# Normalising the attention output instead of the probabilities, with one convolution tap moved into the attention stage

## Chip, cores and metric

The kernel runs on one core of a Trainium2 chip. The metric is device time in microseconds for one launch; the median of three runs before the change is 2514.59 us.

## What is computed

One inference step of a two-layer streaming encoder on 592 frames: 16 meta tokens and 512 prompt frames of one stream, and 64 frames of another. Everything is float32. The part that the change touches is attention: 16 query heads of width 64 in two groups (one group `v` for each of two key/value heads), in 10 chunks of 64 queries, each against at most 192 keys, and a learned sink in the denominator.

```
def sink_softmax(s, sink):
    m = jnp.maximum(jnp.max(s, axis=-1, keepdims=True), sink)
    e = jnp.exp(s - m)
    return e / (jnp.sum(e, axis=-1, keepdims=True) + jnp.exp(sink - m))
...
    p = sink_softmax(s, sink)
    o = jnp.einsum('nbhgqk,nbkhd->nbqhgd', p.astype(v.dtype), vb)
...
...
    glu = cf_a * jax.nn.sigmoid(cf_gate)
    cf_conv, new_cf = causal_dwconv(glu, cf_hist, p['cf_conv_w'])
```

Around it a layer has the projection of 1024 to the query, key, value, convolution and gate parts, three output maps, a merge, and a ConvFFN of width 2816.

## The kernel before

Activations lie channel-major: 8 tiles of 128 channels by 592 frames. A weight panel is 1024 x 128. The big products are made of three single-pass products each (high x high, high x low, low x high halves of the numbers): `panel` (L473) does 8 slices of 6 matmuls of 296 columns. For each panel ScalarE makes the high half (`step`, L735) and VectorE the low half (`step`, L986). The matmuls of attention are plain float32.

The kernel is written engine by engine, in an order fixed by hand. Semaphores carry the dependencies: `pe.wait_ge(x, n)` waits until counter `x` has reached `n`, and everything behind it on the same engine waits too. A layer goes: panels of the gated linear unit (GLU), keys, queries and values, then the attention stage, then the gate panel of the attention branch and its output map, and the rest.

**The 31-tap convolution** runs on VectorE alone, beside the panels: one instruction per tap and channel tile over 622 frames. The first `TAPS_GLU` taps of each tile are done in the GLU stage (`first_taps`, L1019 and L1022), the others later in pairs of tiles (`taps`, L1034: one call is two instructions, for tap `k` and group `g` of tiles). In the attention stage `attention_taps` says which calls are made in which chunk.

**Attention** is pipelined over chunks. TensorE in `attention(n)`: `scores(n,0)` (L552, 4 matmuls of 128 x 128 by the keys), `values(n-2,1)`, `turn(n-1,0)`, `scores(n,1)`, `values(n-1,0)`, `turn(n-1,1)`. The second number is the group. `turn` (L567, L569) transposes the probabilities, four blocks of 128 x 128 and four of 128 x 64, into two PSUM banks. `values` (L585) has the values as stationary operand, 64 columns wide, and streams 256 columns of transposed probabilities; its two halves write PSUM partitions 0 to 63 and 64 to 127, and keys beyond 128 need a second round. A float32 matmul appears in the profile as two instructions, so `values` of a full chunk is x8 and `scores` x8; a transpose is one.

ScalarE per chunk and group: `copy_first` (L844) takes the first transposed bank to SBUF, `exps` (L830, L833) does the exponentials with their sums (five activations, four of them with a read of the sum), `outputs_hi` (L852) makes the high half of the output.

VectorE in `attention(n)`: `denominators(n-1,0)` (L1226, L1228, and L1231, which multiplies the 128 x 4 x 192 probabilities by the inverse denominators), `maxima(n,0)` (L1204, L1209, L1211), `denominators(n-1,1)`, `outputs_lo(n-2,1)` (L1239), `copy_rest(n-1,0)` (L1220), taps, `maxima(n,1)`, `outputs_lo(n-1,0)`, `copy_rest(n-1,1)`, taps. `turn` waits for L1231 (`pn_done`). I call VectorE's instructions of one `attention(n)` its block n.

`attention_end` interleaves the last chunks with the gate panel: `gate_part(k0, k1)` is slices k0 to k1 of it. GpSimd stages the queries (L407, L408).

## Time and profile before

| | us |
|---|---|
| runs | 2513.51, 2514.59, 2515.70 |
| median | 2514.59 |
| the profiled execution, its whole time | 2515.7 |
| its span in the profile | 2514.5 |
| TensorE busy | 2430.3 (97%) |
| VectorE busy | 1660.3 (66%) |
| ScalarE busy | 863.1 (34%) |

The busy time of TensorE is modelled from pipelined matmuls, so a stretch that is 100% busy can hold more or less work; where it is not 100%, TensorE waited. The attention stages are at about 196 to 297 us (layer 0) and 1435 to 1538 us (layer 1), some 8% of the span.

### The profile page before, as it was taken

What the parts mean: (1) busy time and instruction counts of PE and PEld (TensorE: products, weight loads), DVE (VectorE), ACT (ScalarE), POOL (GpSimd) and SP (SyncE); (2) the same over time, 40 slices, a digit from 0 to 9 for tenths busy, and PEclk for the clock granted to TensorE, in tenths of its full rate; (3) what the DMA queues carried; (4) which work ended last, traced back from release to release, by engine and by line L of the source; (5) the groups of instructions that cost most, each with busy time, mean ns of one, the idle gap of its engine ahead of it and who ended that gap; (6) DMA issues with size and microseconds to landing.
All of it is one profiled execution on the core that took longest, in us unless ns stands there. A gap on an engine that the chain in (4) does not pass through costs nothing.

```text
span 2514.5 us, 46470 instructions
## 1 busy us (share of the span) xinstructions
PE 2430.3 (97%) x17474; PEld 2377.4 (95%) x17474; DVE 1660.3 (66%) x2466; ACT 863.1 (34%) x1616; POOL 122.8 (5%) x207
## 2 busy tenths in 40 slices
PE   7997999999999999999999989999999999999997
PEld 7995799999999999999989968999999999999996
DVE  8889777775535663645788896777664357546366
ACT  4224522223523432423432253222244234334243
POOL 0023100000000000000000320000000000000000
PEclk9998999999999999999999989999999999999998
DMA  4220122222232222222232201222222322222222
GB/s 177 83 94 19 27 83 82 77 84 76 87 101 94 76 84 76 84 75 84 94 113 83 85 1 51 81 79 83 76 81 91 106 74 91 76 84 75 84 78 104
DMA packets 57620, 204.35 MB, mean 81 GB/s; under 512 B 8334, under 2 KB 8398, under 8 KB 57262
## 3 DMA queue, kind: packets, MB, share of 16 engines
q1 hardware_dynamic: 52560, 190.03, 22.8%
q0 software_dynamic: 4960, 12.94, 1.8%
q8 instruction: 68, 1.11, 0.2%
q14 instruction: 32, 0.26, 0.0%
HBM read 193.14 MB, written 8.50 MB: 80 GB/s over the span
## 4 chain that ended last, share of the span: by engine, by line
PE 91%; DVE 5%; issue 2%; ACT 1%; DMA 0%; POOL 0%; DVEq 0%; ACTq 0%; SPq 0%; POOLq 0%
PE ps L473 82%; PE ps L502 5%; DVE cf_acc L1034 1%; PE ps L552 1%; PE ps L585 1%; PE ps L567 1%; DVE score_max L1204 1%; DVE w_lo L986 0%; PE ps L513 0%; ACT w_hi L735 0%; PE ps L569 0%; DMA scratch<-scratch 0%; DVE scratch L1220 0%; DVE xn_lo L1084 0%; DVE scratch L1000 0%
## 5 line engine op out<-in xcount | busy, mean ns | idle before, releaser
L473 PE MATMUL ps<-xn_hi,w_hi 128*128 128x296 f32 x3584 | 784.5, 300 | 2.8 <-DVE w_lo L986 2.6
L986 DVE TENSOR_TENSOR w_lo<-raw,w_hi 128x1024 fp32r<-128x1024 f32 x350 | 429.2, 1226 | 541.0 <-ACT w_hi L735 540.3
L735 ACT ACTIVATE w_hi<-raw 128x1024 fp32r<-128x1024 f32 x348 | 369.0, 1060 | 1204.6 <-PE ps L473 1134.9
L473 PE MATMUL ps<-xn_hi,w_lo 128*128 128x296 f32 x3584 | 779.9, 299 | 0.0
L473 PE MATMUL ps<-xn_lo,w_hi 128*128 128x296 f32 x3584 | 778.6, 299 | 0.0
L473 PEld LDWEIGHTS ps<-xn_hi,w_hi 128*128 128x128 f32 x3584 | 582.9, 189 | 4.5 <-DVE w_lo L986 2.9
L473 PEld LDWEIGHTS ps<-xn_lo,w_hi 128*128 128x128 f32 x3584 | 584.8, 189 | 0.0
L473 PEld LDWEIGHTS ps<-xn_hi,w_lo 128*128 128x128 f32 x3584 | 580.1, 188 | 0.0
L473 PE MATMUL ps<-branch_hi,w_hi 128*128 128x296 f32 x1296 | 284.7, 301 | 0.3
L1034 DVE SCALAR_TENSOR_TENSOR cf_acc<-glu,vec,cf_acc 128x622 f32<-128x622 f32 x352 | 283.2, 865 | 0.0
L473 PE MATMUL ps<-branch_hi,w_lo 128*128 128x296 f32 x1296 | 281.9, 299 | 0.0
L473 PE MATMUL ps<-branch_lo,w_hi 128*128 128x296 f32 x1296 | 281.5, 298 | 0.0
L473 PEld LDWEIGHTS ps<-branch_hi,w_hi 128*128 128x128 f32 x1296 | 210.7, 188 | 2.3 <-DVE w_lo L986 1.7
L473 PEld LDWEIGHTS ps<-branch_lo,w_hi 128*128 128x128 f32 x1296 | 211.3, 189 | 0.0
L473 PEld LDWEIGHTS ps<-branch_hi,w_lo 128*128 128x128 f32 x1296 | 209.7, 188 | 0.0
L1414 DVE SCALAR_TENSOR_TENSOR scratch<-scratch,vec 128x594 f32<-128x594 f32 x176 | 147.3, 837 | 36.9 <-ACT scratch L947 30.2
L1460 DVE TENSOR_TENSOR x_q_merged<-x_q_merged,ps 128x592 f32 x48 | 37.0, 771 | 135.0 <-PE ps L473 124.1
L947 ACT ACTIVATE scratch<-scratch,vec 128x594 f32<-128x594 f32 x88 | 70.0, 795 | 161.1 <-DVE scratch L1437 97.3
L1022 DVE SCALAR_TENSOR_TENSOR cf_acc<-glu,vec,cf_acc (+1 forms) x128 | 111.0, 867 | 16.9 <-DVE cf_acc L1022 13.7
L552 PE MATMUL ps<-scratch 128*128 128x192 f32 (+3 forms) x320 | 61.9, 342 | 10.0 <-POOL scratch L408 5.3
L552 PEld LDWEIGHTS ps<-scratch 128*128 128x128 f32 x320 | 55.4, 221 | 12.3 <-POOL scratch L408 5.5
L502 PE MATMUL ps<-xn_hi,w_hi 128*128 128x296 f32 x192 | 45.8, 321 | 17.1 <-DVE w_lo L986 11.2
(159 smaller groups left out, 2241.7 us busy)
## 6 DMA issues: line engine op xcount, KB each, us to landing
raw<-in_weights SPq DMA_DIRECT2D x350, 512.0 KB, 3.2
spill<-x_q_merged POOLq DMA_DIRECT2D x2, 2368.0 KB, 9.3
x_q_merged<-spill POOLq DMA_DIRECT2D x16, 296.0 KB, 3.1
x_q_merged<-in_xt SPq DMA_DIRECT2D x4, 592.0 KB, 7.9
out_y<-x_q_merged SPq DMA_DIRECT2D x8, 296.0 KB, 2.3
scratch<-scratch POOLq DMA_DIRECT2D x72, 18.5 KB, 2.8
con<-in_consts SPq DMA_DIRECT2D x1, 592.0 KB, 11.1
vec<-in_vecs SPq DMA_DIRECT2D x1, 576.0 KB, 5.5
```

Source lines behind the costliest of these rows:

```text
L473: last = nc.tensor.matmul(out[:, h, :], a[:, s, wk], b[:, k, t0 + h * n:t0 + (h + 1) * n], start=(k == 0 and j == 0), stop=(k == nk - 1 an ...
L502: last = nc.tensor.matmul(outs[p][:, h, :], a[:, p, wk], b[:, k, t0 + h * n:t0 + (h + 1) * n], start=(k == 0 and j == 0), stop=(k == nk - ...
L552: last = nc.tensor.matmul(PS[:, 2 * v + i // 2, 256 * (i % 2):256 * (i % 2) + nk], view(O_QS + 512 * v + 128 * i, 128), keys, start=True, ...
L567: last = nc.tensor.transpose(PS[0:n1, 4, 128 * i:128 * i + 128], P[:, 0:n1], ident)
L585: last = nc.tensor.matmul(PS[64 * r:64 * r + 64, 6 + v, 0:256], VV[0:nn, vt, j, 64 * v:64 * v + 64], probs, start=(j == 0), stop=(j == (1 ...
L735: nc.scalar.activation(wh[:, s, :], raw[:, s, :], ACT.Copy).then_inc(hi_done, 1)
L947: nc.scalar.activation(dst, src[:, 0:S_OUT], ACT.Identity, bias=0.0, scale=col(l, "ffw", m * 3)) \
L986: return V.tensor_tensor(wl[:, s, :], raw[:, s, :], f(wh[:, s, :]), ALU.subtract).then_inc(lo_done, 1)
L1022: V.scalar_tensor_tensor(tile(acc, m), src, col(l, "cfw", m * CF_K + k), tile(acc, m), ALU.mult, ALU.add).then_inc(tap_glu, 1)
L1034: V.scalar_tensor_tensor(a, tile(G, 2 * g + t, k, CF_OUT), col(l, "cfw", k + (2 * g + t) * CF_K), a, ALU.mult, ALU.add).then_inc(tap_rest[ ...
L1414: V.scalar_tensor_tensor(dst, src[:, k:k + S_OUT], col(l, "ffw", m * 3 + k), dst, ALU.mult, ALU.add) \
L1460: V.tensor_tensor(halves(kept_tile(X, m, l)), halves(kept_tile(X, m, l)), d_tile(d0 + n + j, half(l)), ALU.add) \
```

## The change

Four things change together.

- The probabilities are not normalised before they are transposed. `turn` waits for the exponentials only.
- `values` has the transposed probabilities as stationary operand (128 columns) and streams 64 columns of values; eight such matmuls in a full chunk, all into one bank (6) for both groups. The output then stands with queries on the partitions; VectorE multiplies it by the inverse denominators on its way to SBUF (`norm_outputs`), and TensorE transposes it back into bank 7 (`turn_back`, two transposes), a chunk later. `outputs_hi` and `outputs_lo` read bank 7.
- The order on each engine is rewritten. `outputs_hi(n-2,1)` now stands behind `exps(n,1)` on ScalarE, and `outputs_lo(n-2,1)` at the end of VectorE's block n. TensorE runs chunks 5 to 8 in a loop with computed addresses, where it had them unrolled.
- `TAPS_GLU` goes from 9 to 8. Eight tap instructions of a layer leave the GLU stage, and blocks 5 to 8 of the attention stage, which had no taps, get one call of two each.

```
-TAPS_GLU = 9
+TAPS_GLU = 8
...
         def turn(l, c, n, v):
-            pe.wait_ge(pn_done, it + 1)
+            pe.wait_ge(p_done, it + 3)
...
         def values(l, c, n, v):
-            pe.wait_ge(ol_done, it + 1)
-            for j, (nn, o) in enumerate(((n1, O_PT1), (n2, O_PT2))):
-                for r in range(2):
-                    if nn:
-                        probs = scr[0:nn, o + 512 * v:o + 512 * v + 512].rearrange("p (i r n) -> p i r n", i=2, r=2)[:, :, r, :]
-                        last = nc.tensor.matmul(PS[64 * r:64 * r + 64, 6 + v, 0:256], VV[0:nn, vt, j, 64 * v:64 * v + 64], probs,
-                                                start=(j == 0), stop=(j == (1 if n2 else 0)))
-            last.then_inc(o_done, 1)
+            pe.wait_ge(on_done, it + 1)
+            for i in range(4):
+                for j, (nn, o) in enumerate(((n1, O_PT1), (n2, O_PT2))):
+                    if nn:
...
+                        last = nc.tensor.matmul(PS[:, 6, 64 * i:64 * i + 64],
+                                                scr[0:nn, o + 512 * v + 128 * i:o + 512 * v + 128 * i + 128], vals,
+                                                start=(i == 0 and j == 0), stop=(j == (1 if n2 else 0)),
+                                                skip_group_check=True)
+            last.then_inc(o_done, 1)
+
+        def turn_back(l, n, v):
+            it = l * 20 + n * 2 + v
+            pe.wait_ge(on_done, it + 2)
             pe.wait_ge(ol_done, it + 1)
+            for j in range(2):
+                last = nc.tensor.transpose(PS[:, 7, 128 * j:128 * j + 128], view(O_ON + 256 * v + 128 * j, 128), ident)
+            last.then_inc(ot_done, 1)
...
         def attention(l, n):
...
             if has(n - 1):
                 turn(l, n - 1, n - 1, 0)
+            if has(n - 2):
+                turn_back(l, n - 2, 0)
             if has(n):
                 scores(l, n, n, 1)
             if has(n - 1):
                 values(l, n - 1, n - 1, 0)
                 turn(l, n - 1, n - 1, 1)
+            if has(n - 2):
+                turn_back(l, n - 2, 1)
...
         def attention_end(l):
...
             values(l, n - 1, n - 1, 1)
             turn(l, n, n, 0)
+            turn_back(l, n - 1, 0)
             pe.wait_ge(p_done, l * 20 + 22)
             gate_part(0, 2)
             values(l, n, n, 0)
             turn(l, n, n, 1)
-            gate_part(2, 4)
+            turn_back(l, n - 1, 1)
+            gate_part(2, 5)
             values(l, n, n, 1)
-            gate_part(4, KT)
+            gate_part(5, 6)
+            turn_back(l, n, 0)
+            turn_back(l, n, 1)
+            gate_part(6, KT)
...
-            for n in range(1, CHUNKS):
+            for n in range(1, 5):
                 attention(l, n)
+            with pe.Fori(5, N_CHUNK) as n:
+                attention(l, n)
+            attention(l, CHUNKS - 1)
...
             def attention(n):
                 for v in range(N_KV):
-                    if has(n - 2 + v):
-                        outputs_hi(n - 2 + v, 1 - v)
                     if has(n - 1):
                         copy_first(n - 1, v)
+                    if has(n - 2) and v == 0:
+                        outputs_hi(n - 2, v)
                     if has(n):
                         exps(n, v)
+                    if has(n - 2) and v == 1:
+                        outputs_hi(n - 2, v)
...
             def denominators(n, v):
...
-                probs = view(O_P + 768 * v, 768).rearrange("p (i n) -> p i n", i=4)[:, :, 0:nk]
-                V.tensor_tensor(probs, probs, rinv[:, v, :].rearrange("p (i o) -> p i o", o=1).to_broadcast([128, 4, nk]),
-                                ALU.mult).then_inc(pn_done, 1)
+
+            def norm_outputs(n, v):
+                it = l * 20 + n * 2 + v
+                dve.wait_ge(rinv_done, it + 3)
+                dve.wait_ge(o_done, it + 3)
+                V.tensor_tensor(view(O_ON + 256 * v, 256).rearrange("p (i n) -> p i n", i=4),
+                                PS[:, 6, 0:256].rearrange("p (i n) -> p i n", i=4),
+                                rinv[:, v, :].rearrange("p (i o) -> p i o", o=1).to_broadcast([128, 4, 64]),
+                                ALU.mult).then_inc(on_done, 1)
...
             def attention_taps(n, late):
                 k = TAPS_GLU + 4
-                static = {1: ((k, 0), (k, 1)), 2: ((k + 1, 0), (k + 1, 1)), 3: ((k, 2), (k - 4, 3)),
-                          4: ((k + 1, 2), (k - 3, 3)), 9: ((k - 2, 3), (k - 1, 3)), 10: ((k, 3), (k + 1, 3))}
-                if isinstance(n, int) and n in static:
+                static = {1: ((k, 0), (k, 1)), 2: ((k + 1, 0), (k + 1, 1)), 3: ((k + 2, 0), (k + 2, 1)),
+                          4: ((k, 2), (k - 4, 3)), 9: ((k + 1, 2), (k + 1, 3)), 10: ((k + 2, 2), (k + 2, 3))}
+                if not isinstance(n, int) or 5 <= n < 9:
+                    if not late:
+                        taps(l, n + (k - 8), 3)
+                elif n in static:
                     taps(l, *static[n][late])

             def attention(n):
                 if has(n - 1):
                     denominators(n - 1, 0)
                 if has(n):
                     maxima(n, 0)
-                if has(n - 1):
-                    denominators(n - 1, 1)
                 if has(n - 2):
-                    outputs_lo(n - 2, 1)
+                    norm_outputs(n - 2, 1)
                 if has(n - 1):
                     copy_rest(n - 1, 0)
                 attention_taps(n, False)
+                if has(n - 2):
+                    outputs_lo(n - 2, 0)
+                if has(n - 1):
+                    denominators(n - 1, 1)
                 if has(n):
                     maxima(n, 1)
                 if has(n - 1):
-                    outputs_lo(n - 1, 0)
+                    norm_outputs(n - 1, 0)
                     copy_rest(n - 1, 1)
                 attention_taps(n, True)
+                if has(n - 2):
+                    outputs_lo(n - 2, 1)
```

## Rows read from the trace of the kernel before

**Rows 1.** The page: busy time of the engines over the whole span.

```profile
PE 2430.3 (97%) x17474; PEld 2377.4 (95%) x17474; DVE 1660.3 (66%) x2466; ACT 863.1 (34%) x1616; POOL 122.8 (5%) x207
```

**Rows 2.** Busy time by stretch: from:to us, length, then each engine; granted clock, DMA.

```profile
60.00:196.40 136.40, 135.65 (x994) 135.41 (x992) 114.63 (x151) 29.71 (x36) 20.23 (x38) 1.00 0.27 86
1310.00:1434.00 124.00, 123.81 (x906) 123.56 (x905) 103.43 (x135) 27.32 (x34) 20.47 (x38) 1.00 0.27 86
247.10:254.95 7.85, 6.71 (x47) 4.98 (x48) 6.79 (x17) 5.04 (x21) 1.88 (x4) 1.00 0.00 0
1439.80:1460.70 20.90, 19.33 (x88) 14.35 (x88) 19.74 (x49) 11.15 (x60) 5.08 (x12) 0.56 0.08 27
1520.00:1525.00 5.00, 2.33 (x13) 1.44 (x14) 4.86 (x11) 2.36 (x11) 0.00 (x0) 0.81 0.01 2
1525.00:1530.00 5.00, 5.00 (x23) 3.89 (x22) 2.70 (x5) 0.60 (x1) 0.00 (x0) 0.50 0.00 0
```

**Rows 3.** Timeline, layer 0: first VectorE instruction of blocks 3, 4, 5, 6, 10.

```profile
223.16 0.15 DVE L1226 TENSOR_TENSOR exp_sums<-exp_sums,sink_exp 128x4 f32<-128x4 f32 x1
...
232.79 0.34 DVE L1226 TENSOR_TENSOR exp_sums<-exp_sums,sink_exp 128x4 f32<-128x4 f32 x1
...
243.06 0.35 DVE L1226 TENSOR_TENSOR exp_sums<-exp_sums,sink_exp 128x4 f32<-128x4 f32 x1
...
251.14 0.14 DVE L1226 TENSOR_TENSOR exp_sums<-exp_sums,sink_exp 128x4 f32<-128x4 f32 x1
...
284.70 0.15 DVE L1226 TENSOR_TENSOR exp_sums<-exp_sums,sink_exp 128x4 f32<-128x4 f32 x1
```

**Rows 4.** Timeline: VectorE in block 6, and a pair of taps in block 9.

```profile
254.10 0.96 DVE L1231 TENSOR_TENSOR scratch<-scratch,inv_den 128x768 f32<-128x768 f32 x1
...
254.97 0.42 DVE L1239 TENSOR_TENSOR branch_lo<-ps,branch_hi 128x256 f32 x1
...
255.31 0.67 DVE L1220 COPY scratch<-ps 64x512 f32<-64x512 f32 x1
...
255.91 0.94 DVE L1204 TENSOR_REDUCE score_max<-ps 128x4 f32<-128x768 f32 x1
...
256.88 0.16 DVE L1209 SCALAR_TENSOR_TENSOR neg_max<-score_max,neg_sink 128x4 f32<-128x4 f32 x1
...
258.01 0.42 DVE L1239 TENSOR_TENSOR branch_lo<-ps,branch_hi 128x256 f32 x1 [0.78 <-ACT branch_hi L852]
...
283.15 1.62 DVE L1034 SCALAR_TENSOR_TENSOR cf_acc<-glu,vec,cf_acc 128x622 f32<-128x622 f32 x2
```

**Rows 5.** Timeline: ScalarE, first and last instruction of one `exps`, then `outputs_hi`.

```profile
258.94 0.20 ACT L830 ACTIVATE sink_exp<-sink_diff 128x4 f32<-128x4 f32 x1
...
260.53 0.22 ACT L833 ACTIVATION_READ_ACCUMULATOR scratch<-ps,neg_max 128x1 f32 x1
...
260.95 0.38 ACT L852 ACTIVATE branch_hi<-ps 128x256 f32 x1 [0.20 <-PE ps L585]
```

**Rows 6.** Timeline: TensorE in block 7: `values`, first transpose of `turn`, `scores`.

```profile
256.08 1.23 PE L585 MATMUL ps<-scratch 128*64 128x256 f32 x8 [0.80 <-issue]
...
257.24 0.33 PE L567 MATMUL ps<-con,scratch 128*128 128x128 f32 x1
...
258.17 1.47 PE L552 MATMUL ps<-scratch 128*128 128x192 f32 x8
...
259.57 1.23 PE L585 MATMUL ps<-scratch 128*64 128x256 f32 x8
```

**Rows 7.** Timeline: weight loads of `scores(1,0)`, whose matmuls have 80 columns.

```profile
206.88 0.97 PEld L552 LDWEIGHTS ps<-scratch 128*128 128x128 f32 x8 [1.97 <-issue]
```

**Rows 8.** Timeline: `turn(2,0)` waiting, in layer 0 and in layer 1.

```profile
224.38 0.33 PE L567 MATMUL ps<-con,scratch 128*128 128x128 f32 x1 [3.00 <-DVE scratch L1231]
...
1462.16 0.33 PE L567 MATMUL ps<-con,scratch 128*128 128x128 f32 x1 [1.35 <-DVE scratch L1231]
```

**Rows 9.** Timeline: gate panel at the end of attention, and the panel after it.

```profile
294.15 0.43 PE L473 MATMUL ps<-xn_lo,w_hi 128*128 128x296 f32 x2
...
297.16 0.43 PE L473 MATMUL ps<-branch_hi,w_hi 128*128 128x296 f32 x2
```

More of the change, by code:

```diff
@@ L71 @@
 Q_N1, Q_VAR, Q_N2, NQ = 0, 1, 2, 3
-TAPS_GLU = 9
+TAPS_GLU = 8
 CHUNKS = N_CHUNK + 1
-O_KD, O_VV, O_QS, O_P, O_PT1, O_PT2 = 0, 1440, 3488, 4512, 6048, 7072
+O_KD, O_VV, O_QS, O_P, O_PT1, O_PT2, O_ON = 0, 1440, 3488, 4512, 6048, 7072, 8096
 O_QR, O_TQ, O_SG = 4512, 6048, 7232
@@ L292, in encoder @@
     den_done, rinv_done = sem("den_done"), sem("rinv_done")
-    pn_done, o_done = sem("pn_done"), sem("o_done")
+    o_done, on_done, ot_done = sem("o_done"), sem("on_done"), sem("ot_done")
     oh_done, ol_done = sem("oh_done"), sem("ol_done")
@@ L579, in values @@
                 pe.wait_ge(pt2_done, it2(l, n, v) + 2)
-            pe.wait_ge(ol_done, it + 1)
-            for j, (nn, o) in enumerate(((n1, O_PT1), (n2, O_PT2))):
-                for r in range(2):
-                    if nn:
-                        probs = scr[0:nn, o + 512 * v:o + 512 * v + 512].rearrange("p (i r n) -> p i r n", i=2, r=2)[:, :, r, :]
-                        last = nc.tensor.matmul(PS[64 * r:64 * r + 64, 6 + v, 0:256], VV[0:nn, vt, j, 64 * v:64 * v + 64], probs,
-                                                start=(j == 0), stop=(j == (1 if n2 else 0)))
-            last.then_inc(o_done, 1)
+            pe.wait_ge(on_done, it + 1)
+            for i in range(4):
+                for j, (nn, o) in enumerate(((n1, O_PT1), (n2, O_PT2))):
+                    if nn:
+                        if isinstance(vt, int):
+                            vals = VV[0:nn, vt, j, 64 * v:64 * v + 64]
+                        else:
+                            vals = scr[0:nn, bass.ds(vt * 256 + (O_VV + 128 * j + 64 * v), 64)]
+                        last = nc.tensor.matmul(PS[:, 6, 64 * i:64 * i + 64],
[6 more added lines that the diff above has]
+            pe.wait_ge(on_done, it + 2)
+            pe.wait_ge(ol_done, it + 1)
+            for j in range(2):
+                last = nc.tensor.transpose(PS[:, 7, 128 * j:128 * j + 128], view(O_ON + 256 * v + 128 * j, 128), ident)
+            last.then_inc(ot_done, 1)
         def attention(l, n):
@@ L674, in branch @@
                      (xh, xl), (bh, bl), half(l))
-            pe.wait_ge(ol_done, l * 20 + 22)
+            pe.wait_ge(ol_done, l * 20 + 21)
             panel(W + P_OA + 1, 1, d_tile(D_OA, half(l)), KT, bh, bl)
@@ L848, in outputs_hi @@
                 q0 = chunk_span(n)[0]
-                act.wait_ge(o_done, l * 20 + n * 2 + v + 3)
-                src = PS[:, 6 + v, 0:256].rearrange("p (t n) -> p t n", n=64)
+                act.wait_ge(ot_done, l * 20 + n * 2 + v + 1)
+                src = PS[:, 7, 0:256].rearrange("p (t n) -> p t n", n=64)
                 dst = bh[:, 4 * v:4 * v + 4, q0:q0 + 64] if isinstance(q0, int) else bh[:, 4 * v:4 * v + 4, bass.ds(q0, 64)]
@@ L1052, in _ @@
         V.sem_inc(pt2_done, 1)
-        V.sem_inc(ol_done, 2)
+        V.sem_inc(on_done, 1)
+        V.sem_inc(ol_done, 1)
         V.sem_inc(rinv_done, 2)
@@ L1222, in denominators @@
             def denominators(n, v):
-                nk = chunk_span(n)[2]
                 it = l * 20 + n * 2 + v
@@ L1236, in outputs_lo @@
                 dve.wait_ge(oh_done, l * 20 + n * 2 + v + 1)
-                src = PS[:, 6 + v, 0:256].rearrange("p (t n) -> p t n", n=64)
+                src = PS[:, 7, 0:256].rearrange("p (t n) -> p t n", n=64)
                 at = slice(q0, q0 + 64) if isinstance(q0, int) else bass.ds(q0, 64)
```

## Prediction

> **What bounds the kernel.** I read the page first. TensorE is busy 97% of the span [rows 1]: only where it waits, or where its own work grows or shrinks, does the time move. The busy time by stretch comes next. In both GLU stages TensorE has no gap worth the name (135.65 of 136.40 us, 123.81 of 124.00) while VectorE is at 83 to 84% [rows 2]. In attention neither engine is full: in a chunk of 7.85 us TensorE shows 6.71 and VectorE 6.79 [rows 2]. The timeline says why. Blocks with two calls of taps are set by VectorE: block 3 takes 9.63 us (223.16 to 232.79), block 4 10.27, while TensorE waits up to 3.00 us for the normalised probabilities [rows 3, 8]. Block 5, without taps, takes 8.08. The five blocks from 251.14 to 284.70 take 33.56 [rows 3]; blocks 6 to 8 are alike at 7.85, so block 9, with taps again, is 10.0. In the short ones VectorE is kept back by a chain: `copy_rest`, `values`, `outputs_hi`, `outputs_lo`, with the wait of 0.78 us in front of the last [rows 4].
>
> **Taps out of the GLU stage.** Eight instructions of 0.78 us a layer (a pair to the next start 1.55, 283.15 to 284.70 [rows 3, 4]) leave a stretch where TensorE does not wait [rows 2]. Worth nothing; the cover is the panels' matmuls. Lower bound of the gain 0, upper bound one tap (0.8) a layer.
>
> **VectorE in attention.** L1231 costs 0.87 us to the next start (254.10 to 254.97). `norm_outputs` isn't in the trace; the nearest row is L1239, also 128 x 256 from PSUM, 0.34 to the next start (254.97 to 255.31) [rows 4]. Bounds 0.34 and, should the broadcast operand cost more, 0.6; I take 0.34. So 1.07 us a full block goes and 1.55 comes in blocks 5 to 8.
>
> **TensorE.** Now `values` takes 1.16 us (256.08 to 257.24), `turn` 0.93 and `scores` 1.40 with its follower's start (258.17 to 259.57), of which 0.1 is latency [rows 6]; I use 1.30. The new `values` has 16 instructions, each with 128 new weight columns and only 64 columns to stream. The nearest row is `scores(1,0)`: there the weight loads, not the 80 columns, set the pace: 8 loads in 0.97 us, the last lasting 0.19, so 0.11 each [rows 7]. That makes 16 x 0.11 = 1.8 us. The lower bound is streaming alone: 192 columns at 1.30/8 = 0.16 us [rows 6], so 64 columns 0.054, and 16 x 0.054 = 0.9. I take 1.82 with 0.06 of latency in it, because row 7 has the same load. Half the loads have only 64 rows, which no row of such width shows.
>
> The Trainium skill (TensorE: Matmul & The Clock Gate, the part on LDWEIGHTS) says that a load costs its columns at 1.2 GHz, whatever its rows: 107 ns here, so 1.7 us for the sixteen. If rows counted instead, the eight half-height loads would bring it to some 1.3.
>
> `turn_back` is two transposes, 2 x 0.11, with latency 0.28. TensorE's work per full chunk goes from 2 x (1.30 + 1.16 + 0.93) = 6.8 to 2 x (1.30 + 1.82 + 0.93 + 0.28) = 8.7 us. This alone exceeds 7.85.
>
> **The new order.** `turn` no longer waits for VectorE: the waits of up to 3.00 us [rows 8] go. What is late next is `outputs_lo(n-2,1)`: it closes VectorE's block, and waits for `outputs_hi`, which stands behind `exps(n,1)`. Behind it on VectorE are the next denominators and maxima, for which ScalarE's next exponentials wait. The ring, start to start: maxima 1.26 (0.97 to L1209's start, two short ones), `norm_outputs` 0.34, `copy_rest` 0.60, one call of taps 1.55, `outputs_lo` 0.34, denominators 0.40, maxima to the ready bias 1.34, a handover 0.10, `exps` 1.81 (258.94 to 260.75), `outputs_hi` 0.38, handovers 0.13, `outputs_lo` 0.34, denominators 0.40 [rows 4, 5]: 9.0 us. The late taps of blocks 3, 4 and 9 lie beside `exps` and are free. So every full block takes 9.0, whether it has one call or two; TensorE's 8.7 is just under it.
>
> Blocks 3 to 9 took 284.70 - 223.16 = 61.5 us and take 7 x 9.0 = 63.0, or 62.8 unrounded: +1.3 a layer. Blocks 3, 4 and 9 win about 2.9, blocks 5 to 8 lose about 4.3.
>
> **Early chunks.** Before block 3 TensorE gets three more short `values` and two `turn_back`. At full clock that is 3 x (0.88 - 0.58) + 2 x 0.22 = 1.4 us, at half clock about 3.0; the stretch in layer 1 has a granted clock of 0.56 with TensorE 92% busy [rows 2]. The cover is the wait at `turn(2,0)`: 3.00 us in layer 0, 1.35 in layer 1 [rows 8]. I take +0.3 in layer 0 and, between 1.6 and 3.0, +2.3 in layer 1.
>
> **The end.** From block 10 to the next panel it was 297.16 - 284.70 = 12.46 us [rows 3, 9]. A gate slice is six matmuls at 3.01/22 (294.15 to 297.16) = 0.82 [rows 9]. The new chain on TensorE from the start of block 10: `turn` 0.93, `turn_back` 0.28, two slices 1.64, `values` 1.82, `turn` and `turn_back` 1.21, three slices 2.46, `values` 1.82, a slice 0.82, `turn_back` 0.28; then a round trip (drain 0.2, `outputs_hi` 0.38, `outputs_lo` 0.42, handovers 0.2: 1.2), because the last `turn_back` needs bank 7 free, and everything behind it waits; `turn_back` 0.28, two slices 1.64: 14.4. +2.0 a layer.
>
> **The clock.** Near the end of layer 1, after waits, the clock falls: from 1525 to 1530 TensorE is busy all 5.0 us at 0.50 [rows 2], that is at 1.2 GHz. It costs 2.5 us, with the edge before it 2.7. The new kernel has TensorE busy there, so I count -2.7. If the fall stays, 0.
>
> **Sum.** Layer 0: 0.3 + 1.3 + 2.0 = 3.6. Layer 1: 2.3 + 1.3 + 2.0 - 2.7 = 2.9. Together +6.5 us on the profiled execution (2515.7, of which 2514.5 is its span): 2522.2. That execution lay 1.1 above the median, so I forecast 2521.
>
> **Rivals.**
> A. The weights load under the streaming and the new `values` takes 0.9. The ring of 9.0 stays, because `values` isn't in it; the early part costs nothing, the end comes to about 11.8 (-0.6), the clock -2.7: 2 x 1.3 - 1.2 - 2.7 = -1.3, so 2513 to 2516. For it: nothing but the low bound. Against: [rows 7].
> B, the other side. As A, and `outputs_lo(n-2,1)` isn't late, because `exps(n,1)` starts earlier than I have it. Then a block is VectorE's own work: 7.17 - 1.07 + 1.55 = 7.6 in blocks 5 to 8 (7.17 is block 4's 10.27 less two calls of taps), 9.2 in 3, 4 and 9. That is 58.0 for 61.5: -3.5 a layer, in sum -7.0 - 1.2 - 2.7 = -11, so 2504. It decides from a ring below 8.2, where blocks 3 to 9 win more than the end loses. For it: before the change VectorE sets the long blocks and loses 1.07 us of work.
> C. The clock. TensorE does more short work, and the row at 0.56 shows that it can be 92% busy and not at 2.4 GHz [rows 2]. If the low level lasts through the full chunks, 8.7 becomes 17 us, +58 a layer; if it lasts only two chunks longer in each layer, or falls again near the end, +5 to +15: 2526 to 2536. Against: in the chunk at 247.10, of which TensorE waits 1.14 us, the clock is 1.00 [rows 2].
> The Trainium skill (same page, the part on PE-mode transpose) says the full clock doesn't engage for transposes, which would favour C; here the transposes of `turn` amid `scores` run at a granted clock of 1.00 [rows 2, 6].
> D. TensorE's computed addresses and loop ends cost more than a queue hides: 0.5 us a chunk in eight chunks, +4, on top of the forecast: 2525. No row of attention on TensorE shows it; VectorE and ScalarE run these chunks in loops at 7.85.
>
> **Chances.** Forecast and D 0.5; A 0.23; B 0.17; C 0.10. A change below 0.2% (5 us) is about what a measurement of this kernel can't tell from none. Forecast is slower mostly, with some of its lower edge in "same"; so faster 0.2, same 0.28, slower 0.52. The range runs from between A and B, 2508, to the mild C, 2532; the forecast's own is 2517 to 2527.
>
> **What would show it.** Blocks 6 to 8 at 9.0 us with `outputs_lo` waiting for `outputs_hi` at their end; `values` of a full chunk at 1.8 us; no wait of `turn` on VectorE; 14.4 us from block 10 to the next panel with a gap of 1.2 between the last two `turn_back`; no stretch at 0.50 near the end of layer 1. Blocks under 8.2 or `values` near 1.0 would prove me wrong towards faster, a clock under 1.00 in the loop towards slower.

## The result, and the profile after

| | us |
|---|---|
| before, median of 4 runs (range) | 2515.14 (2513.51 to 2518.26) |
| after, median of 4 runs (range) | 2576.53 (2571.27 to 2582.93) |
| ratio, 95% interval | 1.0255 (1.0238 to 1.0273) |
| profiled execution of after, its span | 2571.93, 2570.8 |
| forecast, range | 2521, 2508 to 2532 |

The change makes the kernel 61 us slower. The direction was forecast, the size was not: 2576.5 lies 44.5 us above the upper end of the range. All reckoning below is between the spans of the two profiled executions, 2570.8 - 2514.5 = 56.3 us; the one of after is among its shortest (29 executions on record lie between 2571.27 and 2588.20 us).

The page after, to be read against [rows 1]: its span and the busy times.

```profile
span 2570.8 us, 47457 instructions
...
PE 2512.2 (98%) x17842; PEld 2478.5 (96%) x17842; DVE 1644.4 (64%) x2466; ACT 859.2 (33%) x1616; POOL 114.6 (4%) x207
```

TensorE's busy time grows by 81.9 us and its weight loads' by 101.1, on 368 more instructions. That is more than the span grows, so TensorE's waits shrank, as forecast, and its busy time, work at a lower clock included, grew far beyond the forecast. Where it grew, the busy time by stretch tells. First before, then after, each cut where the panel that follows attention starts, in layers 0 and 1.

```profile
196.00:297.10 101.10, 78.76 (x511) 57.81 (x512) 89.94 (x195) 54.03 (x224) 31.52 (x47) 0.93 0.05 11
297.10:1437.00 1139.90, 1130.07 (x8234) 1125.96 (x8232) 733.07 (x1031) 375.03 (x581) 31.46 (x55) 1.00 0.26 85
1437.00:1537.60 100.60, 84.68 (x503) 62.34 (x504) 87.45 (x191) 51.39 (x220) 28.47 (x47) 0.85 0.05 11
```

```profile
196.00:326.00 130.00, 123.06 (x686) 110.94 (x687) 87.57 (x201) 50.29 (x222) 25.50 (x47) 0.83 0.03 8
326.00:1467.00 1141.00, 1132.64 (x8237) 1128.43 (x8235) 727.39 (x1024) 374.82 (x581) 32.60 (x57) 1.00 0.26 85
1467.00:1594.40 127.40, 123.11 (x687) 110.65 (x687) 85.27 (x198) 49.77 (x220) 25.20 (x45) 0.82 0.04 9
```

Everything is in the two attention stages (130.0 for 101.1 us, 127.4 for 100.6); the stretch between them keeps its length to about a microsecond (1141.0 for 1139.9), and behind the second one the rest of the span is as long as it was (2514.5 - 1537.7 = 976.8, 2570.8 - 1594.5 = 976.3). In both stages TensorE is now busy 95 to 97% and the granted clock is lower: 0.83 for 0.93, 0.82 for 0.85.

The timeline of TensorE in half a chunk of layer 0, late in the stage and at full clock, answers to [rows 6]:

```profile
295.85 1.47 PE L552 MATMUL ps<-scratch 128*128 128x192 f32 x8
297.15 2.87 PE L588 MATMUL ps<-scratch 128*128 128x64 f32 x16
299.96 0.33 PE L567 MATMUL ps<-con,scratch 128*128 128x128 f32 x1
...
300.89 0.38 PE L600 MATMUL ps<-con,scratch 128*128 128x128 f32 x2
301.11 1.47 PE L552 MATMUL ps<-scratch 128*128 128x192 f32 x8
```

From start to start: `scores` 1.30 us, `values` 2.81, `turn` 0.93, `turn_back` 0.22. The forecast had 1.30, 1.82, 0.93 and 0.28. Only `values` is wrong, by a full microsecond, in each of 14 calls a layer. A half chunk is 5.26 us (295.85 to 301.11), a chunk 10.5, and TensorE has no wait in it: not the ring of 9.0 sets the pace, but TensorE.

In the middle of the stage it is worse. Here are two half chunks and the windows that they lie in (columns: from:to, length, busy time of TensorE, its weight loads, VectorE, ScalarE and GpSimd, then granted clock and DMA).

```profile
251.37 2.48 PE L552 MATMUL ps<-scratch 128*128 x8
253.68 2.87 PE L588 MATMUL ps<-scratch 128*128 x16
256.49 0.33 PE L567 MATMUL ps<-con,scratch 128*128 128x128 f32 x1
...
258.40 2.38 PE L552 MATMUL ps<-scratch 128*128 x8
```

```profile
246.50:249.90 3.40, 3.40 (x21) 2.86 (x21) 2.05 (x7) 0.23 (x1) 0.79 (x2) 0.99 0.00 0
250.00:253.30 3.30, 3.30 (x15) 3.23 (x14) 2.27 (x4) 2.03 (x9) 0.00 (x0) 0.50 0.00 0
253.50:256.60 3.10, 3.10 (x19) 2.56 (x19) 1.71 (x6) 0.34 (x2) 0.79 (x2) 1.00 0.02 5
```

The half chunk is 7.03 us (251.37 to 258.40), a chunk 14.06. The granted clock alternates: 1.00 (2.4 GHz) while `values` runs, 0.50 (1.2 GHz) during `turn` but for its start, `turn_back` and most of `scores`, again and again, with TensorE busy throughout. `scores` takes 2.31 us where it took 1.30, `turn` and `turn_back` 1.91 for 1.15; `values` is at 2.81 as before. The alternation covers chunks 4 to 7. From the starts of `scores`, chunks 3 to 8 of layer 0 take 9.76, 14.05, 14.06, 14.06, 12.89 and 10.5 us; over 10.5, chunks 4 to 7 lose 3.55 + 3.56 + 3.56 + 2.39 = 13 us to the clock. In layer 1 the same sets in later: after three half chunks of 5.25 us, eight take up to 7.04 and lose 12 us, and from 1565.36 us, the last `scores`, to the next panel it is 29.1 us where layer 0 has 25.1, with a granted clock of 0.76 from 1575 to 1594.4 us where layer 0's end has 1.00: another 4.

So there are two things to find out: why `values` costs 2.81 us, and whether the clock's alternation is real time and goes with it. The first panel behind attention starts at 326.22 us in layer 0, for 297.16 [rows 9], 29.1 late, and at 1594.46 in layer 1, for 1537.66, 56.8 late:

```profile
326.22 0.43 PE L473 MATMUL ps<-branch_hi,w_hi 128*128 128x296 f32 x2
...
1594.46 0.62 PE L473 MATMUL ps<-branch_hi,w_hi 128*128 128x296 f32 x2
```

### The profile page after: what moved, and what is told of

Read it like the earlier page. It is cut to its first block, busy times and chain, and to the rows that moved or that the text cites. A ratio compares the mean times of both kernels' runs of the same rounds, so it can differ in the third digit from the quotient of the medians.

```text
span 2570.8 us, 47457 instructions
## 1 busy us (share of the span) xinstructions
PE 2512.2 (98%) x17842; PEld 2478.5 (96%) x17842; DVE 1644.4 (64%) x2466; ACT 859.2 (33%) x1616; POOL 114.6 (4%) x207
## 4 chain that ended last, share of the span: by engine, by line
PE 94%; DVE 4%; ACT 1%; issue 1%; DMA 0%; POOL 0%; DVEq 0%; ACTq 0%; SPq 0%; POOLq 0%
PE ps L473 81%; PE ps L502 5%; PE ps L588 4%; PE ps L552 2%; PE ps L567 1%; PE ps L569 1%; DVE w_lo L1014 1%; DVE cf_acc L1062 0%; PE ps L600 0%; ACT w_hi L761 0%; PE ps L513 0%; DMA scratch<-scratch 0%; DVE xn_lo L1113 0%; DVE scratch L1028 0%; DVE x_q_merged L1509 0%
## 5 line engine op out<-in xcount | busy, mean ns | idle before, releaser
L473 PE MATMUL ps<-xn_hi,w_hi 128*128 128x296 f32 x3584 | 784.4, 300 | 2.9 <-DVE w_lo L1014 2.9
L1062 DVE SCALAR_TENSOR_TENSOR cf_acc<-glu,vec,cf_acc 128x622 f32<-128x622 f32 x368 | 295.6, 861 | 0.0
L588 PEld LDWEIGHTS ps<-scratch 128*128 128x128 f32 (+3 forms) x576 | 88.5, 194 | 19.6 <-issue 2.6
L588 PE MATMUL ps<-scratch 128*128 128x64 f32 (+5 forms) x576 | 103.7, 297 | 2.7 <-DVE scratch L1249 1.5
L1050 DVE SCALAR_TENSOR_TENSOR cf_acc<-glu,vec,cf_acc (+1 forms) x112 | 97.0, 866 | 14.0 <-DVE cf_acc L1050 10.9
L552 PE MATMUL ps<-scratch 128*128 (+4 forms) x320 | 74.0, 389 | 10.5 <-POOL scratch L408 5.3
## 6 DMA issues: line engine op xcount, KB each, us to landing
con<-in_consts SPq DMA_DIRECT2D x1, 592.0 KB, 11.5
```

Source lines behind the costliest of these rows:

```text
L473: last = nc.tensor.matmul(out[:, h, :], a[:, s, wk], b[:, k, t0 + h * n:t0 + (h + 1) * n], start=(k == 0 and j == 0), stop=(k == nk - 1 an ...
L552: last = nc.tensor.matmul(PS[:, 2 * v + i // 2, 256 * (i % 2):256 * (i % 2) + nk], view(O_QS + 512 * v + 128 * i, 128), keys, start=True, ...
L588: last = nc.tensor.matmul(PS[:, 6, 64 * i:64 * i + 64], scr[0:nn, o + 512 * v + 128 * i:o + 512 * v + 128 * i + 128], vals, start=(i == 0 ...
L1050: V.scalar_tensor_tensor(tile(acc, m), src, col(l, "cfw", m * CF_K + k), tile(acc, m), ALU.mult, ALU.add).then_inc(tap_glu, 1)
L1062: V.scalar_tensor_tensor(a, tile(G, 2 * g + t, k, CF_OUT), col(l, "cfw", k + (2 * g + t) * CF_K), a, ALU.mult, ALU.add).then_inc(tap_rest[ ...
```

## Experiments

The kernels ran in three groups, each with runs of the kernel before on the same chip: medians 2517.53 us (j_outer, other_columns, wide, j_outer_wide), 2517.35 (taps_only, j_outer_taps9 and both hi_first) and 2516.22 (the rest). Ratios are to those. Edits are to the kernel after, if nothing else is said. A "call" below is one `values` of a full chunk: keys 1 to 128 of the chunk are the first round (`j` = 0, weights of 128 rows), keys 129 to 192 the second (64 rows). The change loops over the four blocks `i` outside and the two rounds inside, so the weight loads alternate 128, 64, 128, 64 rows.

### e1_j_outer: the rounds outside

```
-            for i in range(4):
-                for j, (nn, o) in enumerate(((n1, O_PT1), (n2, O_PT2))):
+            for j, (nn, o) in enumerate(((n1, O_PT1), (n2, O_PT2))):
+                for i in range(4):
```

> The changed kernel with the two loops of its values exchanged: four matmuls with 128 rows of keys, then four with the rest (64 rows in a full chunk), where the changed kernel alternates. Same matmuls, same operands. Theory 1 (what makes the new values take 2.81 us instead of 1.8 is the alternation): values of a full chunk falls to 1.8 us, as the eight instructions of 80 rows, which don't alternate, have 0.10 each. A full chunk is then 9.0 us at the full clock. Theory 2 (the clock falls because values streams little): with values shorter there is less of that, and the whole time lies between 2520 (clock full in the loop) and 2545 (it still falls in some chunks). Rival (each load of 128 columns is slow here for another reason, such as the computed addresses): values stays at 2.8 and the time at 2570 to 2583.

Measured: 2528.51 us (2526.70 to 2530.76, 5 runs), ratio 1.0042 (1.0028 to 1.0056). The same sixteen instructions in another order bring back 48 of the 61 us. TensorE in block 7:

```profile
256.80 1.47 PE L552 MATMUL ps<-scratch 128*128 x8
258.11 2.08 PE L588 MATMUL ps<-scratch 128*128 x16
260.12 0.33 PE L567 MATMUL ps<-con,scratch 128*128 128x128 f32 x1
```

`values` takes 2.01 us to the next start instead of 2.81, though not the 1.8 of theory 1, and the alternation of the clock is gone (1.00 from 226 to 306 us in layer 0, and from 1480 to 1520 us, in a fence further below). VectorE shows the wait that the forecast named, `outputs_lo` for the `outputs_hi` that stands behind `exps(n,1)`:

```profile
250.30 0.42 DVE L1272 TENSOR_TENSOR branch_lo<-ps,branch_hi 128x256 f32 x1 [1.80 <-ACT branch_hi L878]
...
259.60 0.42 DVE L1272 TENSOR_TENSOR branch_lo<-ps,branch_hi 128x256 f32 x1 [1.80 <-ACT branch_hi L878]
```

A block is 9.30 us (250.30 to 259.60); the forecast had a ring of 9.0. Whether it is that ring, e5 tells. What e1 alone doesn't tell is what it is in the order that costs: the rows of the loads, or the second matmul adding to columns that the one just before it wrote.

### e2_other_columns: rows alternate, columns don't

The second round writes to columns of its own, so no matmul adds to another's. Left out is what keys beyond the first 128 of a chunk give: their sums are not read.

```
-  last = nc.tensor.matmul(PS[:, 6, 64 * i:64 * i + 64], ...
-                          start=(i == 0 and j == 0), stop=(j == (1 if n2 else 0)), ...
+  last = nc.tensor.matmul(PS[:, 6, 256 * j + 64 * i:256 * j + 64 * i + 64], ...
+                          start=(i == 0 and j == 0), stop=True, ...
```

> The changed kernel, its values still alternating between 128 and 64 rows, but the matmuls of the second half write other columns of the bank instead of adding to the ones just written. It leaves the keys beyond 128 out of the output. If the cost of 2.81 us lies in adding to columns written just before, values falls to 1.8 us. If it lies in the alternation of the rows loaded, it stays at 2.8 us, and so does the whole time (2570 to 2583).

Measured: 2578.35 us (1 run), span 2577.1. Of the groups by shape, the 64-row matmuls of `values` in the looped chunks 5 to 8 (count, busy us, mean ns of one, idle before):

```profile
L588 PE MATMUL ps<-scratch 64*128 x128 | 27.6, 296 | 0.0
```

This group has the same 27.6 us in the kernel after, digit for digit, and 17.6 in e1, and a half chunk at full clock takes 5.25 us as there. The clock alternates here too. It isn't the adding to the same columns.

### e13_equal_rows: columns alternate, rows don't

The order is that of the change, but the second round has 128 rows as well, with the values of the first round. The computation changes: what the keys beyond 128 contribute is replaced by other data.

```
-                for j, (nn, o) in enumerate(((n1, O_PT1), (n2, O_PT2))):
+                for j, (nn, o) in enumerate(((n1, O_PT1), (128 if n2 else 0, O_PT2))):
...
-                            vals = VV[0:nn, vt, j, 64 * v:64 * v + 64]
+                            vals = VV[0:nn, vt, 0, 64 * v:64 * v + 64]
```

> The changed kernel, its values alternating between the two buffers of transposed probabilities as before, but the second matmul of each pair has 128 rows like the first (it takes old contents for the upper 64 rows, and the values of the first half of the keys). The output is wrong in the keys beyond 128. If the change of the number of rows between neighbouring loads costs the 1 us, values of a full chunk falls to 1.8 to 2.0 us. If the alternation between two buffers costs it, values stays at 2.8.

Measured: 2523.58 us (1 run), span 2522.4.

```profile
257.60 1.47 PE L552 MATMUL ps<-scratch 128*128 x8
259.13 1.99 PE L588 MATMUL ps<-scratch 128*128 x16
260.96 0.28 PE L567 MATMUL ps<-con,scratch 128*128 128x128 f32 x1
...
266.61 1.47 PE L552 MATMUL ps<-scratch 128*128 x8
```

With more work (128 rows where there were 64) a call takes 1.83 us (259.13 to 260.96), 0.98 less than in the kernel after, and 48.4 us of span go (2570.8 to 2522.4). e1 keeps the 64-row loads and is cheap, e13 keeps the order and is cheap, e2 changes only the columns and is not: the price is that the number of rows changes from one load to the next. The clock is 1.00 from 226 us to the end of the stage here too, and a chunk takes 9.01 us (257.60 to 266.61). The forecast's 1.82 was the right price of sixteen loads of one height. The call of the kernel after changes height eight times (seven inside, one into `turn`): 0.98/8 = 0.12 us each. e1 changes twice: 0.18/2 = 0.09.

### e7_wide: more columns in the order of the change

Each matmul of `values` streams 128 columns instead of 64, both groups' values; half of the result isn't read. Order and rows are those of the change. The kernel does more work; if the clock's alternation is real time, it can still be faster.

```
-                            vals = VV[0:nn, vt, j, 64 * v:64 * v + 64]
+                            vals = VV[0:nn, vt, j, 0:128]
...
-                        last = nc.tensor.matmul(PS[:, 6, 64 * i:64 * i + 64],
+                        last = nc.tensor.matmul(PS[:, 6, 128 * i:128 * i + 128],
```

> The changed kernel, order of its values unchanged, but each matmul streams 128 columns of values (both groups) where it streamed 64; half of the result isn't read. This is more work for TensorE, and the loads stay. Clock theory (the clock falls because values streams little for 2.8 us): the falls to 1.2 GHz in the chunks get rarer or vanish, and although values gets no shorter (2.8 to 3.2 us), chunks 4 to 7 go from 14.06 us to 10.5 to 11.5 and the whole time to 2535 to 2555. Rival (the clock falls for the transposes or the small waits): falls stay, time 2570 to 2590.

Measured: 2565.38 us (2564.49 to 2568.77, 4 runs), ratio 1.0193 (1.0176 to 1.0210), span 2563.3. A window of layer 0 (columns as above) and TensorE in half a chunk:

```profile
250.00:260.00 10.00, 10.00 (x62) 8.43 (x63) 6.17 (x16) 3.79 (x17) 1.13 (x3) 1.00 0.00 0
```

```profile
253.09 1.47 PE L552 MATMUL ps<-scratch 128*128 x8
254.39 3.30 PE L588 MATMUL ps<-scratch 128*128 x16
257.62 0.33 PE L567 MATMUL ps<-con,scratch 128*128 128x128 f32 x1
...
258.77 1.47 PE L552 MATMUL ps<-scratch 128*128 x8
```

The clock stays at 1.00 from 240 to 320 us of layer 0, and from 1520 to 1580 in layer 1, where the kernel after has 0.75 to 0.90 in windows of 20 us; a chunk takes 2 x 5.68 = 11.36 us where it took 14.06, and the kernel is 11 us faster with more work in it. So the alternation is real time. It isn't wholly gone: in layer 0 one half chunk takes 6.45 us, in layer 1 two take 7.74 and 6.24, with a granted clock of 0.82 from 1480 to 1510 us. The run was expected between 2535 and 2555 and missed that. The chunk of 11.36 lies within the 10.5 to 11.5 expected, but `values` takes 3.23 us (254.39 to 257.62), 0.42 more, and it does so in all 28 calls, 12 us, also where the kernel after is at full clock already. With the rows alternating, the wider stream isn't hidden.

### e8_j_outer_wide: the same with the rounds outside

e1 with the 128 columns of e7.

> Both: loops exchanged and 128 columns streamed. If the loads set the pace of values at 0.107 us an instruction, 128 columns (also 0.107 us) lie beside them and values is 1.8 us; the clock is full in the loop; the time is 2518 to 2526, near the forecast for the change. If streaming and loading add up, values is 2.6 us or more and the time 2545 or more.

Measured: 2526.41 us (2521.80 to 2530.13, 8 runs), ratio 1.0034 (1.0022 to 1.0046), just outside the 2518 to 2526 expected; e1 had 1.0042 (1.0028 to 1.0056), so no difference. A call is 2.07 us (251.56 to 253.63) for e1's 2.01, against 1.8 expected.

Loads of one height hide 64 more columns almost wholly (+0.06 us a call); loads of alternating height don't (+0.42). The difference, 0.36 over six more changes of height, is 0.06 a change: the time of streaming 64 columns once (192 columns take 0.16 [rows 6], so 64 take 0.054). From that it looks as if, where the height changes, the load doesn't run beside the stream ahead of it. That reading is worked out from the numbers; no row shows the overlap itself.

### e3_taps_only: the kernel before with only the taps moved

The edit is to the kernel before: `TAPS_GLU = 8` and the table and loop of `attention_taps` of the change, nothing else.

```
-TAPS_GLU = 9
+TAPS_GLU = 8
```

> The kernel before with the taps of the change alone: TAPS_GLU 8 and its table, so that blocks 5 to 8 get one call of two taps each, and nothing else. Theory (VectorE has 0.79 us of waiting in such a block and the GLU stage gains nothing): each of the blocks 5 to 8 grows by 1.55 less what the wait covers, 0.8 to 1.5 us, so +3 to +6 a layer and 2521 to 2527 us. Rival (the tap that leaves each GLU step frees TensorE): 2508 to 2514.

Measured: 2521.93 us (2519.25 to 2523.62, 10 runs), ratio 1.0017 (1.0007 to 1.0027). Starts of `scores`:

```profile
269.21 1.47 PE L552 MATMUL ps<-scratch 128*128 128x192 f32 x8
...
277.79 1.47 PE L552 MATMUL ps<-scratch 128*128 128x192 f32 x8
```

A chunk that took 7.84 takes 8.58 (269.21 to 277.79), the one before it 8.62. A tap call of 1.55 costs 0.7 to 0.8 in a chunk that had a wait to fill. By the medians the kernel is 4.6 us slower, less than the 6 to 12 expected for two layers, though the absolute time lies in the range. Nothing is seen to come back from the GLU stage: in the profiled executions the attention stage begins no earlier (198.04 us for 196.36).

### e5_j_outer_taps9: e1 with the taps where they were

> The changed kernel with the loops of values exchanged, and TAPS_GLU 9 with the old table: the reordered attention without the moved taps. In the loop blocks the ring of VectorE and ScalarE loses 1.55 us and falls to 7.4, so TensorE's own 8.7 to 9.0 us sets the chunk, and blocks 5 to 8 take about 8.8 where they took 9.3: 1 to 2 us a layer less than with the moved taps, 2524 to 2527. If the ring isn't what bounds, no difference.

Measured: 2529.18 us (2528.48 to 2530.01, 4 runs), ratio 1.0052 (1.0033 to 1.0070), above the 2524 to 2527 expected and not distinguishable from e1. VectorE's blocks 6 and 7:

```profile
263.41 0.42 DVE L1272 TENSOR_TENSOR branch_lo<-ps,branch_hi 128x256 f32 x1 [2.13 <-ACT branch_hi L878]
...
272.71 0.42 DVE L1272 TENSOR_TENSOR branch_lo<-ps,branch_hi 128x256 f32 x1 [2.13 <-ACT branch_hi L878]
```

A block is still 9.30 us (263.41 to 272.71) with its taps gone; the wait for `outputs_hi` grew from 1.80 to 2.13. So the ring that the forecast added up, with 1.55 us of taps in it, isn't what holds the block at 9.3. The rows of e1 show what does:

```profile
265.99 0.16 DVE L1240 TENSOR_TENSOR sink_diff<-neg_max,neg_sink 128x4 f32<-128x4 f32 x1
```

```profile
266.15 0.60 ACT L870 ACTIVATE scratch<-ps 128x512 f32<-128x512 f32 x1 [2.25 <-PE ps L569]
266.64 0.20 ACT L856 ACTIVATE sink_exp<-sink_diff 128x4 f32<-128x4 f32 x1
```

The last input of `exps(n,1)` from VectorE is there at 266.15, but `exps` begins at 266.64, right behind `copy_first` (L870), which has waited 2.25 us for `turn` on TensorE. The way round is `values(n-1,0)`, `turn(n-1,1)`, `copy_first`, `exps(n,1)`, `outputs_hi`, `outputs_lo`, denominators, maxima, `norm_outputs`, `copy_rest` and the next `values`. It has TensorE's `values` in it and no taps; the early taps stand behind `copy_rest`, beside it.

### e9_hi_first: the ring opened

In e1, `outputs_hi` of both groups goes ahead of `exps` on ScalarE.

```
-                    if has(n - 2) and v == 0:
+                    if has(n - 2):
                         outputs_hi(n - 2, v)
                     if has(n):
                         exps(n, v)
-                    if has(n - 2) and v == 1:
-                        outputs_hi(n - 2, v)
```

> The changed kernel with the loops of values exchanged, and outputs_hi(n-2,1) ahead of exps(n,1) on ScalarE. Ring theory: VectorE's only wait in a loop block, 1.80 us for outputs_hi, goes; a full chunk falls from 9.3 to TensorE's own work, 8.8 to 9.0, so 4 to 6 us in sum over 14 chunks, 2522 to 2525. Rival (TensorE is the bound already, or exps(n,1) now comes late by the turning back): 2527 to 2532.

Measured: 2521.43 us (2514.06 to 2525.04, 10 runs), ratio 1.0019 (1.0007 to 1.0031), span 2516.1.

```profile
255.43 1.47 PE L552 MATMUL ps<-scratch 128*128 x8
...
264.26 1.47 PE L552 MATMUL ps<-scratch 128*128 x8
```

```profile
256.52 0.43 DVE L1270 TENSOR_TENSOR branch_lo<-ps,branch_hi 128x256 f32 x1 [0.42 <-ACT branch_hi L878]
```

The wait shrinks from 1.80 to 0.42, and the chunk from 9.29 to 8.83 us (255.43 to 264.26): TensorE's own work, forecast at 8.7. The time lies just under the 2522 to 2525 expected. With this `values` the chunk can't go below that, and the old chunk was 7.84.

### e10_hi_first_taps9

e9 with the taps of the kernel before.

> As the kernel with outputs_hi first, and the taps as before the change (TAPS_GLU 9, old table). If TensorE's work bounds every chunk by then, the taps are hidden and this one is within 1 us of the other. If VectorE's 7.6 us a block still matters somewhere, it is 1 to 4 us faster. The attention chunks can't come under 8.7 us, so against the kernel before the blocks 5 to 8 stay 0.9 us longer: 2518 to 2524, not under 2515.

Measured: 2520.16 us (2517.59 to 2522.37, 10 runs), ratio 1.0013 (1.0003 to 1.0023). Within the 2518 to 2524 expected and not distinguishable from e9; the chunk is 8.83 too. With TensorE as the bound, the place of the taps is indifferent.

### e14_j_outer_unrolled: the loop

e1, with TensorE's chunks 5 to 8 unrolled again.

```
-            for n in range(1, 5):
+            for n in range(1, CHUNKS):
                 attention(l, n)
-            with pe.Fori(5, N_CHUNK) as n:
-                attention(l, n)
-            attention(l, CHUNKS - 1)
```

> The changed kernel with the loops of values exchanged, and TensorE's chunks 5 to 8 unrolled as before the change. If computed addresses and loop ends cost something on TensorE, the chunks 6 to 8 fall from 9.29 us to the 9.0 that the ring gives, about 2 us in sum; if a queue hides them, no difference to 2528.5 beyond noise.

Measured: 2528.25 us (2525.81 to 2529.86, 4 runs), ratio 1.0049 (1.0034 to 1.0065); e1 had 2528.51. Its chunks take 9.20 us for e1's 9.29, less of a gain than the 0.3 expected, and in the whole time the loop and its computed addresses cost nothing that shows.

### e15_end and e16_end_taps9: the end rearranged

e9 ended its last chunk as the change does:

```profile
297.37 0.41 PE L600 MATMUL ps<-con,scratch 128*128 128x128 f32 x2 [1.02 <-DVE branch_lo L1270]
...
299.25 0.43 PE L473 MATMUL ps<-branch_hi,w_hi 128*128 128x296 f32 x2
```

e15 puts two gate slices between the last two `turn_back`. e16 is e15 with the old taps.

```
-            gate_part(2, 5)
+            gate_part(2, 4)
             values(l, n, n, 1)
-            gate_part(5, 6)
             turn_back(l, n, 0)
+            gate_part(4, 6)
             turn_back(l, n, 1)
             gate_part(6, KT)
```

> outputs_hi first and loops of values exchanged, and in attention_end the last two turn_back are kept apart by two slices of the gate panel (gate 2 to 4, values(9,1), turn_back(9,0), gate 4 to 6, turn_back(9,1), gate 6 to 8). The round trip of 1.2 us between them is covered: 1.0 to 1.4 us a layer, 2 to 3 in all, so 2518 to 2519, at most equal to the kernel before (2517).

> The same with the taps as before the change. 2517 to 2518: equal to the kernel before within what can be told. It would beat it only if TensorE's cold stretch at the start of attention came out short in most runs.

Measured: e15 2514.58 us (2513.89 to 2520.19, 11 runs), ratio 0.9996 (0.9987 to 1.0005); e16 2519.13 (2512.84 to 2521.42, 11 runs), ratio 1.0006 (0.9996 to 1.0015). e15 lies below its 2518 to 2519, e16 above its 2517 to 2518; their intervals overlap, so the place of the taps is not told apart here.

```profile
297.70 0.38 PE L600 MATMUL ps<-con,scratch 128*128 128x128 f32 x2
...
299.56 0.43 PE L473 MATMUL ps<-branch_hi,w_hi 128*128 128x296 f32 x2
```

The wait of 1.02 us is gone: from the first gate slice to the panel it is 12.2 us (from 287.33) for e9's 13.5 (from 285.78). In this one execution of each, the slices began 1.6 us later in e15, ahead of where the two kernels differ, so layer 0 shows no gain at the panel. Layer 1 does: its panel starts at 1537.93 us for e9's 1539.63, and the granted clock from 1520 to 1530 us, which was 0.83 in e9, is 1.00 in e15.

e15 is the best version of the change that was run and is as fast as the kernel before, not faster. Its gain over e9 is at the edge of what the runs resolve (0.9987 to 1.0005 against 1.0007 to 1.0031). Giving each group its own columns of bank 7, which would take the round trip out altogether, was not tried.

## Why the prediction was wrong

The step that failed is a term of the sum: "I take 1.82 with 0.06 of latency in it, because row 7 has the same load." Row 7 has eight loads of one height. The call has eight of 128 rows and eight of 64, in alternation, and takes 2.81. The text saw that half the loads had only 64 rows and that no row showed it, and then let this uncertainty point downwards only, to 1.3; it went up. The Trainium skill (TensorE: Matmul & The Clock Gate, the part on LDWEIGHTS) says that a load costs its columns at 1.2 GHz whatever its rows, 107 ns here. For equal heights the runs come near the estimate by that figure (e13: 1.83 us for sixteen, 1.7 estimated). For alternating heights the measurement decides: 2.81 for the same columns.

With that term the chunk changes hands. TensorE's work per full chunk becomes 2 x (1.30 + 2.81 + 0.93 + 0.22) = 10.5 us, above the ring of 9.0, so TensorE sets the chunk. And the clock alternates. Taking only the order away (e1) ends both and gives back 2570.8 - 2527.5 = 43 us of span.

**Rival C** was in the text with a chance of 0.10, and was priced either at +5 to +15 or, if lasting, at +58 a layer. What came is between: 13 us in layer 0 and 16 in layer 1, in part of the chunks and in part of each, 4 of the 16 near the end. Its evidence against was a chunk at clock 1.00 [rows 2] with the old `values`; no row could show the clock under the new sequence. The Trainium skill (same page, the part on PE-mode transpose) says that the full clock doesn't engage for transposes. Here the low level does fall on `turn` and `turn_back`, but on most of `scores` too, and in e1, e7 and e9 the same transposes run at 1.00; so transposes alone don't bring it.

**The terms that e1 lays bare.** With the rounds outside, the kernel is the one that was forecast, but for `values` at 2.01. Its block starts on VectorE (3 and 10, in layer 0 and layer 1), beside those of before in [rows 3] and these of layer 1:

```profile
223.53 0.27 DVE L1254 TENSOR_TENSOR exp_sums<-exp_sums,sink_exp 128x4 f32<-128x4 f32 x1
...
287.26 0.15 DVE L1254 TENSOR_TENSOR exp_sums<-exp_sums,sink_exp 128x4 f32<-128x4 f32 x1
...
1468.93 0.15 DVE L1254 TENSOR_TENSOR exp_sums<-exp_sums,sink_exp 128x4 f32<-128x4 f32 x1
...
1533.40 0.15 DVE L1254 TENSOR_TENSOR exp_sums<-exp_sums,sink_exp 128x4 f32<-128x4 f32 x1
```

```profile
1460.71 0.35 DVE L1226 TENSOR_TENSOR exp_sums<-exp_sums,sink_exp 128x4 f32<-128x4 f32 x1
...
1522.49 0.15 DVE L1226 TENSOR_TENSOR exp_sums<-exp_sums,sink_exp 128x4 f32<-128x4 f32 x1
```

With e1's first panels behind attention at 302.06 and 1551.17 (before 297.16 and 1537.66) these give, in us:

| | forecast | e1, layer 0 | forecast | e1, layer 1 |
|---|---|---|---|---|
| ahead of block 3 | +0.3 | +0.4 | +2.3 | +3.3 |
| blocks 3 to 9 | +1.3 | +2.2 | +1.3 | +2.7 |
| block 10 to the panel | +2.0 | +2.3 | +2.0 | +2.6, with the clock |
| clock | 0 | 0 | -2.7 | in the row above |
| sum | +3.6 | +4.9 | +2.9 | +8.6 |

For instance 287.26 - 223.53 = 63.7 for the 61.5 of before, and 302.06 - 287.26 = 14.8 for 12.5. So:

- Ring: forecast 9.0, measured 9.30 in e1 and 9.01 in e13. `outputs_lo` waits for `outputs_hi` as forecast, but the way round is another. The forecast's goes through the early taps (1.55) and VectorE's maxima into `exps(n,1)`, and without taps it would be 7.4; e5 has no taps there and stays at 9.30, and in e1 `exps` begins behind `copy_first`, which waits for `turn`. That this ring, with `values` in it, comes to nearly the same sum is luck. Rival A's "`values` isn't in it" falls with it.
- End: forecast 14.4, measured 14.8 in e1, 16.9 in the kernel after with its long `values`. The gap between the last two `turn_back` was forecast at 1.2: in the kernel after they start at 322.93 and 324.34, with a wait of 1.02.
- The gain of 2.7 from the clock at the end of layer 1 didn't come in e1. The end of layer 1 takes 1551.17 - 1533.40 = 17.8 us where layer 0's takes 14.8: the low level came again, beside waits. The windows of e1 in layer 1, its cold start and its end:

```profile
1460.00:1470.00 10.00, 10.00 (x46) 9.74 (x46) 7.09 (x16) 4.78 (x22) 1.37 (x4) 0.53 0.00 1
...
1480.00:1520.00 40.00, 39.61 (x297) 37.02 (x296) 33.56 (x83) 23.07 (x99) 12.87 (x18) 1.00 0.00 0
...
1530.00:1540.00 10.00, 9.01 (x61) 8.50 (x59) 6.90 (x17) 3.44 (x13) 0.00 (x0) 0.83 0.01 2
```

- `norm_outputs`: forecast 0.34, the cheaper bound. It shows 0.42 us of duration, as L1239 did [rows 4]. Right.
- Taps out of the GLU stage: forecast worth nothing, and e3 agrees. In the attention stage the forecast let one early call cost its 1.55 us in the ring; it costs nothing that shows (e5, e10).
- No wait of `turn` on VectorE: right.
- A slip of the working: the stretch from 251.14 to 284.70 us holds four blocks, 6 to 9, and not five; the sums after it use four.
- Rival D, the loop: false (e14). Rivals A and B needed a `values` of 0.9 us and a ring under 8.2: neither came, even with the ring open (e9: 8.83, TensorE's own work).

Had `values` been priced at 2.81, the same text would have given 10.5 us in chunks 3 to 9, +10.5 a layer, and +2.0 for the two calls at the end: 25 us in all, about 2546. What is then missing is about the clock's 13 and 16 us.

What stays open is why the clock alternates in just this kernel. That it goes with a `values` of another length and the same engine order is shown, shorter (e1, e13) or, but for three half chunks, longer (e7); why is not. It lasted eight half chunks with `values` at 2.81 and a half chunk of 5.26 at full clock, in the kernel after and in e2, one or two with 5.68 (e7) and none with 4.65 (e1).

## What to carry to other kernels

When a loop order alternates matmuls of different contraction heights, price the alternation itself: order the calls so that those of equal height stand together. Where the trace has no row for a property of a new instruction (here half height among full height), leave the uncertainty open in both directions, and ask what happens to the whole stage if the term is half as large again. Rows of the old sequence at full clock don't vouch for the clock under a new one: leave it open, with its price at the lower level. And test a ring that was added up by taking one of its terms out: here the sum was nearly right and the way round was not.

## What the chip showed that was not expected

- Sixteen loads and matmuls of 128 x 128 weights and 64 columns: 1.83 us at one height (e13), 2.01 with two changes of height (e1), 2.81 with eight (the kernel after); 0.09 to 0.12 us a change. Doubling the columns adds 0.06 a call with two changes and 0.42 with eight.
- The granted clock can alternate between 1.00 and 0.50 within each half chunk of 7.03 us while TensorE is busy the whole time, and a kernel that does more work (e7) is then faster: 2565.4 for 2576.5.
- During the alternation `scores` lasts 2.76 us at 230.29 and 2.09 at 279.46, a tenth of a microsecond less each half chunk: the place where the clock rises moves through it. Then the alternation ends. In e2 it goes from 2.76 at 250.85 to 2.08 at 300.03 and ends there.
